# Three modulation columns in each round of the first up stage instead of two, with the loops written out

## The chip, the cores and the metric

The kernel runs on one core of a Trainium2 chip. The metric is the device time of one execution in microseconds (us), lower is better. Of several executions the median is taken.

## The reference, cut to what matters

Two transformer blocks follow each other on a sequence of 512 tokens of width 1024, all in 32-bit floats. The first block ends in a feed-forward network (FFN) with a short causal convolution; the second block is modulated by a vector that is the product of a condition and a large matrix. This is the part that the change touches:

```python
def conv_ffn(h, w_up, dw_w, dw_b, w_down):          # first block, FFN_DIM = 2816
    u = causal_dwconv(h @ w_up, dw_w) + dw_b        # width 3, w_up is 1024 x 5632
    a, v = jnp.split(u, 2, axis=-1)
    return (jax.nn.silu(a) * v) @ w_down            # w_down is 2816 x 1024

def second_block(x, c, ada_w, ada_b, ...):
    cond = jax.nn.silu(c)                           # one vector of 1024
    mod = cond @ ada_w[l] + ada_b[l]                # ada_w is 1024 x 6144
    shift_m, scale_m, gate_m, shift_f, scale_f, gate_f = jnp.split(mod[:, None, :], N_MOD, axis=-1)
    h = rms_norm_2(x, mix_norm_g[l]) * (1 + scale_m) + shift_m
    ...
```

`mod` depends on nothing in the first block, so it may be computed at any time before the second block begins. The norm at the head of the second block is the first to need it.

## The kernel before

**Tiles.** Activations lie transposed, features on 128 partitions and 512 tokens along the row. A tile is 128 output features: TensorE multiplies its weights with the activations and sums over the input features in one PSUM bank. To keep the accuracy of 32 bits each product is made of three matmuls (high x high, high x low, low x high; lines L2283 to L2285), so a tile over 1024 inputs (8 pieces of 128) is 24 matmuls of 128x512. Tiles are numbered through the whole program: the up stage of the first FFN is tiles 58 to 101 (`S_UP` = 58, 44 tiles), its down stage, called the output stage here, tiles 102 to 125 (`S_DOWN` = 102): eight output tiles, each in three parts over 8, 7 and 7 pieces, in the order part 1 of two outputs, part 2 of them, part 3 of them, then the next two outputs.

**Weights.** A weight goes through three engines before TensorE can use it. The sync engine's queue (SP) issues a load of two tiles at once, a unit of up to 1 MB, into one of two buffers `raw`; unit n holds tiles 2n and 2n+1, and `unit(n)` waits for `lo_done`, that is until both tiles that were in this buffer have been split. ScalarE (ACT) rounds a tile into `w_hi` (`hi`, L1251 in the up stage, L920 elsewhere), and GpSimd (POOL) subtracts that from `raw` into `w_lo` (`lo`, L820). There are four `w_hi` and four `w_lo`, so a tile's `hi` waits until TensorE has finished the tile four before it. PSUM banks of the up stage go round by four as well: a tile can begin when the tile four before it has been read out for good (`freed`).

**A round of the up stage** is four tiles, two features of `a` (j = 0, 1) and two of `v` (j = 2, 3); there are 11 rounds. For each tile ACT does `hi` of the tile four ahead, then a biased copy out of PSUM (L1258, which waits for the previous round's `g_lo` of the same buffer), and for `a` a SiLU (L1262). VectorE (DVE) adds the two other taps of the convolution (L1936 and L1939, "taps" below), which frees the bank. Then DVE multiplies the two halves (L1951, the products), ACT rounds the result into `g_hi` (L1265), and DVE stores the rest in `g_lo` (L1955). ACT's order behind this is fixed: `g_hi` twice, the next round's table load and dummy SiLU (L1242), the next round's `hi`.

**A modulation column** is 128 of the 6144 outputs of `cond @ ada_w`, 48 in all. SP loads its 512 KB of weights into one of two buffers (`ada_load`, L730; it waits for `ada_summed` until the column two before is done), and DVE reduces it (`ada_reduce`: one TENSOR_SCALAR at L1884, seven SCALAR_TENSOR_TENSOR at L1887 into PSUM, a transpose at L1892, a reduction at L1895). Six columns (`ADA_EARLY`) are done ahead of the up stage, 22 (`ADA_UP`) in it, two in each round: one behind the taps of j = 1 and one at the end of the round. The other 20 stand in the output stage, 16 places with one or two each. Behind them DVE gathers all columns (`ada_columns`), TensorE adds them up, and `mod` is there.

DVE, ACT, POOL and SP each work through their own instructions in the order of the program, so a wait holds up whatever stands behind it on the same engine. Both loops over rounds are hardware loops (`Fori`) on DVE and on SP.

Of the kernel before, what the change touches and what calls it, by code (L numbers as in the profile page):

```python
# [7 lines left out]
F32 = mybir.dt.float32  # L8
# [7 lines left out]
P = 128  # L16
D = 1024
T = 512
KD = D // P
# [27 lines left out]
ADA_EARLY = 6  # L47
ADA_UP = FT

# [109 lines left out]
def build(nc, a, out):  # L159
# [5 lines left out]
    with ctx:  # L165
# [546 lines left out]
        def _(sp):  # L712
# [43 lines left out]
            unit(S_UP // 2 + 3)  # L756
            w = a["ffn_w_up"][0]
            with sp.Fori(0, FT // 2 - 2) as i:
                for half in range(2):
                    n = S_UP // 2 + 4 + half  # L760
                    sp.wait_ge(lo_done, i * 4 + (2 * n - 2))
                    sp.dma_start(raw[n % 2][:, :].rearrange("p (k n) -> p k n", k=KD),
                                 k_tiles(w, 0, KD, i * 256 + (512 + half * FFN))).then_inc(raw_in[n % 2], 16)
                    n = ADA_EARLY + 2 + half
                    ada_load(n, i * 256 + n * P, i * 2 + (n - 1))
            n = ADA_EARLY + ADA_UP - 2
            for m in range(4):
                unit(S_DOWN // 2 + m)
                ada_load(n + m)
            next_ada = itertools.count(n + 4)  # L770
            for m in range(24):
                if m % 2:
                    unit((S_DOWN + 7 + m) // 2)
                for _ in range(2 if m % 4 == 2 else 1):
                    k = next(next_ada)
                    if k < NMOD * KD:
                        ada_load(k)
            for n in range((S_FH + 8) // 2, S_UP2 // 2):
                unit(n)
# [696 lines left out]
        def _(dve):  # L1476
# [440 lines left out]
            def ffn_dve(s0, second):  # L1917
# [4 lines left out]
                dve.sem_inc(g_lo_done, 2)  # L1922
                with dve.Fori(0, FT // 2) as i:
                    for j in range(4):
                        half, t = j // 2, j % 2
                        src = ps[BANK[s0 + j]]
                        if half and second:
# [12 lines left out]
                                                 in1=u[:, t, 2:T], op0=ALU.mult, op1=ALU.add).then_inc(freed["dve"], 1)  # L1940
                        if j == 1 and not second:
                            ada_reduce(ADA_EARLY, i * 16 + 16 * (ADA_EARLY // 2 + 1), i)
                    for t in range(2):
# [8 lines left out]
                    for t in range(2):  # L1952
                        k = i * 2 + t
                        dve.wait_ge(g_hi_done, i * 2 + (second * FT + t + 1))
                        dve.tensor_tensor(g_lo[:, bass.ds(k, 1), :].rearrange("p a n -> p (a n)"), uv[:, t, :],  # L1955
                                          g_hi[:, bass.ds(k, 1), :].rearrange("p a n -> p (a n)").bitcast(F32),
                                          ALU.subtract).then_inc(g_lo_done, 1)
                    if not second:
                        ada_reduce(ADA_EARLY + 1, i * 16 + 16 * (ADA_EARLY // 2 + 1), i)

# [21 lines left out]

            next_ada = itertools.count(ADA_EARLY + ADA_UP)
            for n in range(20):
                if n % 6 >= 4:
                    dve.wait_ge(tile_done, S_DOWN + n + 1)
                    residual2(n, slice(0, T)).then_inc(freed["dve"], 1)
                if n < 16:
                    for _ in range(2 if n % 4 == 2 else 1):
                        m = next(next_ada)  # L1990
                        ada_reduce(m, 16 * (m // 2 + 1))
                if n == 16:
                    ada_columns()
                if n >= 6 and n % 6 in (0, 1):
                    add_square2((n - 6) // 6 * 2 + n % 6)
# [935 lines left out]
```

## Time and profile before

| what | value |
|---|---|
| median of 3 runs | 1353.09 us (1351.69 to 1357.69) |
| span of the profiled execution | 1350.1 us, first to last instruction |
| TensorE busy | 1333.5 us, 99% of the span |
| VectorE busy | 802.3 us, 59% |
| ScalarE and GpSimd busy | 618.4 us and 619.3 us, 46% each |
| granted TensorE clock over the span | 0.999 of full speed |

No time of its own is listed for the profiled execution beside its span, which leaves out what lies before the first and behind the last instruction; the span is 3.0 us under the median of the runs. Matmuls are pipelined, so a busy row of TensorE counts overlapping instructions and can't be read as TensorE at its peak; the distance between the starts of two matmuls is the better measure. An engine that waits costs nothing as long as nobody waits for it.

### The profile page before, as it was taken

To read this page: it belongs to the slowest core of one execution; us is meant where nothing else is said; L and a number is where in the kernel's file an instruction comes from. 1 tells how busy PE (TensorE), PEld (TensorE's weight loads), DVE (VectorE), ACT (ScalarE), POOL (GpSimd) and SP (SyncE) were. 2 spreads that over 40 slices of the span, in tenths; PEclk is the share of its full clock that TensorE was granted. 3 is DMA by queue.
4 is the path that set the end of the run, shared out by engine and by line. 5 is a ranking of instruction groups with operands and counts; after the bars stand their busy time and mean duration, and the time that the engine had idled before them with its cause. 6 is when DMAs were issued, how large, how long until landed. Compare 5 with 4: busy or idle time off the path is not lost.

```text
span 1350.1 us, 21809 instructions
## 1 busy us (share of the span) xinstructions
PE 1333.5 (99%) x8014; PEld 1125.5 (83%) x8014; DVE 802.3 (59%) x1626; ACT 618.4 (46%) x1064; POOL 619.3 (46%) x334
## 2 busy tenths in 40 slices
PE   8999999999999999999999998999999999999998
PEld 7878888888998888888889976788998888888887
DVE  5898875456778676767897968714652323221222
ACT  7237566464354545453223535675453434432222
POOL 7545232126364444444544479623354444444441
PEclk9999999999999999999999999999999999999999
DMA  7931121115535444445663232122132222233221
GB/s 218 228 99 47 49 63 49 32 35 171 169 109 160 150 152 146 145 130 164 210 196 122 78 94 65 33 63 63 64 124 93 93 93 93 94 99 104 86 86 63
DMA packets 188315, 146.22 MB, mean 108 GB/s; under 512 B 21561, under 2 KB 186659, under 8 KB 188240
## 3 DMA queue, kind: packets, MB, share of 16 engines
q1 hardware_dynamic: 186528, 144.59, 34.9%
q8 instruction: 50, 0.82, 0.3%
q10 hardware_dynamic: 1200, 0.36, 0.1%
q0 software_dynamic: 512, 0.25, 0.1%
q14 instruction: 25, 0.20, 0.0%
HBM read 143.08 MB, written 2.10 MB: 108 GB/s over the span
## 4 chain that ended last, share of the span: by engine, by line
PE 91%; POOL 4%; DVE 2%; issue 1%; ACT 1%; DMA 0%; DVEq 0%; POOLq 0%; ACTq 0%
PE ps L2283 27%; PE ps L2285 27%; PE ps L2284 27%; POOL w_lo L820 2%; PE ps L2477 2%; PE ps L2533 1%; PE ps L2562 1%; POOL hg L656 1%; PE ps L2762 1%; DVE qd L2077 1%; DVE hf L2085 1%; POOL kd_odd L652 0%; PE ps L2735 0%; PE ps L2367 0%; PE ps L2806 0%
## 5 line engine op out<-in xcount | busy, mean ns | idle before, releaser
L820 POOL TENSOR_TENSOR w_lo<-raw,w_hi 128x1024 fp32r<-128x1024 f32 (+2 forms) x224 | 518.5, 2318 | 666.5 <-ACT w_hi L920 401.6
L2283 PE MATMUL ps<-h_hi,w_hi 128*128 128x512 f32 (+1 forms) x1336 | 497.2, 372 | 0.0
L2284 PE MATMUL ps<-h_lo,w_hi 128*128 128x512 f32 (+1 forms) x1336 | 493.3, 369 | 0.0
L2285 PE MATMUL ps<-h_hi,w_lo 128*128 128x512 f32 (+1 forms) x1336 | 493.0, 369 | 0.0
L2283 PEld LDWEIGHTS ps<-h_hi,w_hi 128*128 128x128 f32 x1336 | 251.8, 188 | 46.0 <-issue 4.7
L2285 PEld LDWEIGHTS ps<-h_hi,w_lo 128*128 128x128 f32 x1336 | 251.8, 188 | 42.8
L2284 PEld LDWEIGHTS ps<-h_lo,w_hi 128*128 128x128 f32 x1336 | 251.9, 189 | 40.7
L920 ACT ACTIVATE w_hi<-raw 128x1024 fp32r<-128x1024 f32 (+2 forms) x136 | 133.5, 984 | 215.3 <-PE ps L2285 194.5
L1251 ACT ACTIVATE w_hi<-raw 128x1024 fp32r<-128x1024 f32 x88 | 93.3, 1060 | 211.8 <-PE ps L2285 211.8
L2283 PE MATMUL ps<-g_hi,w_hi 128*128 128x512 f32 (+1 forms) x394 | 144.9, 368 | 0.0
L2285 PE MATMUL ps<-g_hi,w_lo 128*128 128x512 f32 (+1 forms) x394 | 144.4, 366 | 0.0
L2284 PE MATMUL ps<-g_lo,w_hi 128*128 128x512 f32 (+1 forms) x394 | 144.3, 366 | 0.0
L1887 DVE SCALAR_TENSOR_TENSOR ps<-ada,cond,ps 128x128 f32<-128x128 f32 x336 | 119.6, 356 | 12.0
L2283 PEld LDWEIGHTS ps<-g_hi,w_hi 128*128 128x128 f32 x394 | 74.3, 189 | 12.2
L2284 PEld LDWEIGHTS ps<-g_lo,w_hi 128*128 128x128 f32 x394 | 74.3, 189 | 12.1
L2285 PEld LDWEIGHTS ps<-g_hi,w_lo 128*128 128x128 f32 x394 | 74.3, 189 | 12.0
L1936 DVE SCALAR_TENSOR_TENSOR sq<-ps,small,sq 128x511 f32<-128x511 f32 x44 | 33.0, 750 | 78.1 <-ACT sq L1258 74.8
L2208 DVE SCALAR_TENSOR_TENSOR xT<-ps,small,xT 128x256 f32<-128x256 f32 (+1 forms) x22 | 13.3, 604 | 106.1 <-PE ps L2285 106.1
L1655 DVE SCALAR_TENSOR_TENSOR ps<-z,small,ps 128x512 f32<-128x512 f32 x106 | 70.4, 754 | 0.0
L1930 DVE TENSOR_TENSOR hn<-ps,sq 128x512 f32<-128x512 f32 x22 | 15.2, 691 | 85.9 <-ACT sq L1262 85.9
L1122 ACT ACTIVATE sc<-sc,stat 128x128 f32<-128x128 f32 (+3 forms) x64 | 35.5, 557 | 26.7 <-DVE stat L1668 26.5
L1806 DVE COPY pT<-ps 128x128 f32<-128x128 f32 (+3 forms) x32 | 15.7, 490 | 48.1 <-PE ps L2533 27.0
(373 smaller groups left out, 1703.1 us busy)
## 6 DMA issues: line engine op xcount, KB each, us to landing
ada<-in_ada_w SPq DMA_DIRECT2D x48, 512.0 KB, 3.8
raw<-in_ffn_w_up SPq DMA_DIRECT2D x22, 1024.0 KB, 4.9
raw<-in_w_up SPq DMA_DIRECT2D x22, 1024.0 KB, 4.9
raw<-in_w_in SPq DMA_DIRECT2D x21, 1024.0 KB, 5.1
raw<-in_ffn_w_down SPq DMA_DIRECT2D x8, 896.0 KB, 5.9
raw<-in_w_down SPq DMA_DIRECT2D x8, 896.0 KB, 4.6
raw<-in_w_in SPq DMA_DIRECT2D x16, 256.0 KB, 3.7
raw<-in_w_out SPq DMA_DIRECT2D x4, 1024.0 KB, 5.2
```

The lines of the kernel that those rows point to most:

```text
L820: pool.tensor_tensor(w_lo[slot % 4][:, 0:nk, :], part[:, :, slot % 2 * P:(slot % 2 + 1) * P], w_hi[slot % 4][:, 0:nk, :].bitcast(F32), ALU ...
L920: act.activation(w_hi[s % 4][:, 0:nk, :], part[:, :, s % 2 * P:(s % 2 + 1) * P], ACT.Copy).then_inc(hi_done, 1)
L1122: act.activation(x, x, ACT.Exp, scale=-1.0, bias=stat[:, 2 * (j % 2) + g:2 * (j % 2) + g + 1], accum_out=stat[:, 4 + 2 * (j % 2) + g:5 + 2 ...
L1251: act.activation(w_hi[s % 4][:, :, :], part[:, :, s % 2 * P:(s % 2 + 1) * P], ACT.Copy).then_inc(hi_done, 1)
L1655: ins = dve.scalar_tensor_tensor(out=out, in0=src, scalar=w, in1=was, op0=ALU.mult, op1=ALU.add)
L1806: dve.tensor_copy(pT[:, m % 2, 1, 0:L2], ps[7][:, 0:L2]).then_inc(pw_copied, 1)
L1887: dve.scalar_tensor_tensor(out=acc, in0=src, scalar=c, in1=acc, op0=ALU.mult, op1=ALU.add).then_inc(ada_scaled, 1)
L1936: dve.scalar_tensor_tensor(out=u[:, t, 1:T], in0=src[:, 0:T - 1], scalar=col(wname, m + wide), in1=u[:, t, 1:T], op0=ALU.mult, op1=ALU.add ...
L2283: pe.matmul(out_ap, w, x, start=first, stop=False, **kw)
L2284: pe.matmul(out_ap, w, xl, start=False, stop=False, **kw)
L2285: return pe.matmul(out_ap, wl, x, start=False, stop=last, **kw)
L2477: ins = pe.matmul(ps[4 + g][:, 0:L], queries[i][g][part][:, t * P:(t + 1) * P], keys[b][g][:, 0:L], start=part == 0, stop=part == 1)
```

## The change

A round of the first up stage now reduces three columns: one behind the taps of j = 1, one behind the taps of j = 3 (ahead of the products), one at the end. `ADA_UP` becomes 33, and nine columns are left for the output stage, one in each of its first nine places. The loops over rounds of DVE (first FFN only; the second keeps its hardware loop) and of SP are written out, which turns waits that were computed in registers into constants. On SP each round's order is now column, unit, column, unit, column; in the output stage's first units, one or two columns stand ahead of each unit instead of behind it.

```diff
@@ -45,7 +45,7 @@
 S_OUT2, S_UP2, S_DOWN2, S_END = 148, 156, 200, 224
 
 ADA_EARLY = 6
-ADA_UP = FT
+ADA_UP = 3 * (FT // 2)
 
 
 ALL = LEVELS + [128, 256]
@@ -754,27 +754,23 @@
                 unit(S_UP // 2 + n)
                 ada_load(2 * n + 3)
             unit(S_UP // 2 + 3)
-            w = a["ffn_w_up"][0]
-            with sp.Fori(0, FT // 2 - 2) as i:
-                for half in range(2):
-                    n = S_UP // 2 + 4 + half
-                    sp.wait_ge(lo_done, i * 4 + (2 * n - 2))
-                    sp.dma_start(raw[n % 2][:, :].rearrange("p (k n) -> p k n", k=KD),
-                                 k_tiles(w, 0, KD, i * 256 + (512 + half * FFN))).then_inc(raw_in[n % 2], 16)
-                    n = ADA_EARLY + 2 + half
-                    ada_load(n, i * 256 + n * P, i * 2 + (n - 1))
-            n = ADA_EARLY + ADA_UP - 2
+            next_ada = itertools.count(ADA_EARLY + 2)
+            for i in range(FT // 2 - 2):
+                ada_load(next(next_ada))
+                unit(S_UP // 2 + 4 + 2 * i)
+                ada_load(next(next_ada))
+                unit(S_UP // 2 + 5 + 2 * i)
+                ada_load(next(next_ada))
             for m in range(4):
+                ada_load(next(next_ada))
+                if m % 2:
+                    ada_load(next(next_ada))
                 unit(S_DOWN // 2 + m)
-                ada_load(n + m)
-            next_ada = itertools.count(n + 4)
-            for m in range(24):
-                if m % 2:
-                    unit((S_DOWN + 7 + m) // 2)
-                for _ in range(2 if m % 4 == 2 else 1):
-                    k = next(next_ada)
+            for n in range(S_DOWN // 2 + 4, (S_FH + 8) // 2):
+                for k in (next(next_ada), next(next_ada)):
                     if k < NMOD * KD:
                         ada_load(k)
+                unit(n)
             for n in range((S_FH + 8) // 2, S_UP2 // 2):
                 unit(n)
             w = a["w_up_2"][0]
@@ -1920,7 +1916,13 @@
                 wide = FT if second else 2 * FT
                 per = 2 if second else 4
                 dve.sem_inc(g_lo_done, 2)
-                with dve.Fori(0, FT // 2) as i:
+                def column(m):
+                    ada_reduce(ADA_EARLY + m, 16 * ((ADA_EARLY + m) // 2 + 1))
+
+                def at(k):
+                    return bass.ds(k, 1) if second else slice(k, k + 1)
+
+                def one_round(i):
                     for j in range(4):
                         half, t = j // 2, j % 2
                         src = ps[BANK[s0 + j]]
@@ -1938,8 +1940,8 @@
                         dve.wait_ge(tap1_done, n)
                         dve.scalar_tensor_tensor(out=u[:, t, 2:T], in0=src[:, 0:T - 2], scalar=col(wname, m),
                                                  in1=u[:, t, 2:T], op0=ALU.mult, op1=ALU.add).then_inc(freed["dve"], 1)
-                        if j == 1 and not second:
-                            ada_reduce(ADA_EARLY, i * 16 + 16 * (ADA_EARLY // 2 + 1), i)
+                        if j % 2 and not second:
+                            column(3 * i + j // 2)
                     for t in range(2):
                         if second:
 
@@ -1952,11 +1954,18 @@
                     for t in range(2):
                         k = i * 2 + t
                         dve.wait_ge(g_hi_done, i * 2 + (second * FT + t + 1))
-                        dve.tensor_tensor(g_lo[:, bass.ds(k, 1), :].rearrange("p a n -> p (a n)"), uv[:, t, :],
-                                          g_hi[:, bass.ds(k, 1), :].rearrange("p a n -> p (a n)").bitcast(F32),
+                        dve.tensor_tensor(g_lo[:, at(k), :].rearrange("p a n -> p (a n)"), uv[:, t, :],
+                                          g_hi[:, at(k), :].rearrange("p a n -> p (a n)").bitcast(F32),
                                           ALU.subtract).then_inc(g_lo_done, 1)
                     if not second:
-                        ada_reduce(ADA_EARLY + 1, i * 16 + 16 * (ADA_EARLY // 2 + 1), i)
+                        column(3 * i + 2)
+
+                if second:
+                    with dve.Fori(0, FT // 2) as i:
+                        one_round(i)
+                else:
+                    for i in range(FT // 2):
+                        one_round(i)
 
             ffn_dve(S_UP, 0)
             gain_squared = stat[:, 56:56 + KD]
@@ -1980,16 +1989,14 @@
                 dve.scalar_tensor_tensor(out=sq[:, 0, cols], in0=src, scalar=g, in1=sq[:, 0, cols],
                                          op0=ALU.mult, op1=ALU.add).then_inc(sums_added, 1)
 
-            next_ada = itertools.count(ADA_EARLY + ADA_UP)
             for n in range(20):
                 if n % 6 >= 4:
                     dve.wait_ge(tile_done, S_DOWN + n + 1)
                     residual2(n, slice(0, T)).then_inc(freed["dve"], 1)
-                if n < 16:
-                    for _ in range(2 if n % 4 == 2 else 1):
-                        m = next(next_ada)
-                        ada_reduce(m, 16 * (m // 2 + 1))
-                if n == 16:
+                m = ADA_EARLY + ADA_UP + n
+                if m < NMOD * KD:
+                    ada_reduce(m, 16 * (m // 2 + 1))
+                if m == NMOD * KD:
                     ada_columns()
                 if n >= 6 and n % 6 in (0, 1):
                     add_square2((n - 6) // 6 * 2 + n % 6)
```

On DVE this is a round before, in the loop, from the taps of j = 0; the register instructions that compute waits are left out (`sq` is the buffer of `a`, `hn` that of `v`, `ada_130` and `ada_131` are the two column buffers, `biased` is ACT's copy).

```order
L1936 SCALAR_TENSOR_TENSOR sq<-ps,small,sq 128x511
...
L1884 TENSOR_SCALAR ps<-ada_130,cond 128x128 [waits ada_in0]
...
L1936 SCALAR_TENSOR_TENSOR hn<-ps,small,hn 128x511
...
L1950 REGISTER_ALU [waits silu_done]
L1951 TENSOR_TENSOR hn<-hn,sq 128x512 [waits freed_by_dve]
...
L1955 TENSOR_TENSOR g_lo<-hn,g_hi 128x512
L1884 TENSOR_SCALAR ps<-ada_131,cond 128x128 [waits ada_in1,ada_scaled]
...
L1923 COMPARE_AND_BRANCH
```

And this is the same place now, from the last taps (j = 3) of one round to the first taps of the next.

```order
L1938 SCALAR_TENSOR_TENSOR hn<-ps,small,hn 128x511 [waits biased]
L1941 SCALAR_TENSOR_TENSOR hn<-ps,small,hn 128x510 [waits tap1_done]
L1880 TENSOR_SCALAR ps<-ada_131,cond 128x128 [waits ada_in1,ada_scaled]
L1883 SCALAR_TENSOR_TENSOR ps<-ada_131,cond,ps 128x128 [waits ada_scaled] x7
L1888 STREAM_TRANSPOSE ps<-ps 128x128 [waits ada_summed,ada_scaled]
L1891 TENSOR_REDUCE ps<-ps 128x4 [waits ada_scaled]
L1953 TENSOR_TENSOR hn<-hn,sq 128x512 [waits freed_by_dve,silu_done] x2
L1957 TENSOR_TENSOR g_lo<-hn,g_hi 128x512 [waits g_hi_done] x2
L1880 TENSOR_SCALAR ps<-ada_130,cond 128x128 [waits ada_in0,ada_scaled]
...
L1938 SCALAR_TENSOR_TENSOR sq<-ps,small,sq 128x511 [waits biased]
```

A whole column now stands between the last taps and the products, and the branch and its register instructions are gone.

On SP these are the loads from the up stage's last to the fifth of the output stage, before (`raw` from `in_ffn_w_down` are the units 51 to 55):

```order
L720 DMA raw_50<-in_ffn_w_down 128x8x256 [waits lo_done]
L730 DMA ada_130<-in_ada_w 128x8x128 [waits ada_summed]
L720 DMA raw_49<-in_ffn_w_down 128x7x256 [waits lo_done]
L730 DMA ada_131<-in_ada_w 128x8x128 [waits ada_summed]
L720 DMA raw_50<-in_ffn_w_down 128x7x256 [waits lo_done]
L730 DMA ada_130<-in_ada_w 128x8x128 [waits ada_summed]
L720 DMA raw_49<-in_ffn_w_down 128x8x256 [waits lo_done]
L730 DMA ada_131<-in_ada_w 128x8x128 [waits ada_summed]
```

And this is the same place now, to unit 54:

```order
L730 DMA ada_131<-in_ada_w 128x8x128 [waits ada_summed]
L720 DMA raw_50<-in_ffn_w_down 128x8x256 [waits lo_done]
L730 DMA ada_130<-in_ada_w 128x8x128 [waits ada_summed]
L730 DMA ada_131<-in_ada_w 128x8x128 [waits ada_summed]
L720 DMA raw_49<-in_ffn_w_down 128x7x256 [waits lo_done]
L730 DMA ada_130<-in_ada_w 128x8x128 [waits ada_summed]
L720 DMA raw_50<-in_ffn_w_down 128x7x256 [waits lo_done]
L730 DMA ada_131<-in_ada_w 128x8x128 [waits ada_summed]
L730 DMA ada_130<-in_ada_w 128x8x128 [waits ada_summed]
L720 DMA raw_49<-in_ffn_w_down 128x8x256 [waits lo_done]
```

Each unit of the output stage now stands behind loads that wait for columns of DVE, where before it waited for POOL's `lo` with at most one column's load between two units.

## Rows read from the trace of the kernel before

**Rows 1.** Stretches; busy us (instructions) of PE, PEld, DVE, ACT, POOL; clock, DMA share, GB/s.
```profile
392.00:623.00 231.00, 231.00 (x1055) 192.77 (x1054) 162.80 (x342) 115.42 (x154) 105.00 (x44) 1.00 0.45 142
623.00:700.00 77.00, 77.00 (x341) 63.75 (x340) 67.72 (x187) 18.84 (x22) 40.68 (x44) 1.00 0.66 203
...
770.00:860.00 90.00, 83.14 (x1001) 63.89 (x1000) 69.58 (x95) 41.88 (x102) 78.01 (x29) 1.00 0.29 83
```

**Rows 2.** TensorE in order of time; start, duration, line, operation.
```profile
400.64 0.40 PE L2283 MATMUL ps<-h_hi,w_hi 128*128 128x512 f32 x1
...
618.04 0.39 PE L2285 MATMUL ps<-h_hi,w_lo 128*128 128x512 f32 x1
618.27 0.39 PE L2283 MATMUL ps<-g_hi,w_hi 128*128 128x512 f32 x1
```

**Rows 3.** Waits of TensorE's weight loads, 370 to 770 us, the whole answer.
```profile
PEld ps L2595 <- issue: 0.4, 1, 0.4
PEld ps L2657 <- DVE sq L1980: 0.4, 1, 0.4
```

**Rows 4.** VectorE in order of time, a steady round; in brackets the idle time before.
```profile
555.06 0.75 DVE L1936 SCALAR_TENSOR_TENSOR hn<-ps,small,hn 128x511 f32<-128x511 f32 x1 [3.63 <-ACT hn L1258]
...
556.62 1.28 DVE L1951 TENSOR_TENSOR hn<-hn,sq 128x512 f32<-128x512 f32 x2
558.23 1.30 DVE L1955 TENSOR_TENSOR g_lo<-hn,g_hi 128x512 f32 x2 [0.32 <-ACT g_hi L1265]
559.44 0.35 DVE L1884 TENSOR_SCALAR ps<-ada,cond 128x128 f32<-128x128 f32 x1
...
563.79 0.75 DVE L1936 SCALAR_TENSOR_TENSOR sq<-ps,small,sq 128x511 f32<-128x511 f32 x1 [0.36 <-issue]
...
565.95 0.75 DVE L1936 SCALAR_TENSOR_TENSOR sq<-ps,small,sq 128x511 f32<-128x511 f32 x1 [0.49 <-ACT sq L1258]
...
567.51 0.35 DVE L1884 TENSOR_SCALAR ps<-ada,cond 128x128 f32<-128x128 f32 x1
...
571.45 0.75 DVE L1936 SCALAR_TENSOR_TENSOR hn<-ps,small,hn 128x511 f32<-128x511 f32 x1
...
576.82 0.75 DVE L1936 SCALAR_TENSOR_TENSOR hn<-ps,small,hn 128x511 f32<-128x511 f32 x1 [3.63 <-ACT hn L1258]
```

**Rows 5.** VectorE in the output stage: two columns, one behind the other.
```profile
681.50 0.35 DVE L1884 TENSOR_SCALAR ps<-ada,cond 128x128 f32<-128x128 f32 x1
...
685.20 0.34 DVE L1884 TENSOR_SCALAR ps<-ada,cond 128x128 f32<-128x128 f32 x1
```

**Rows 6.** ScalarE in order of time, the same steady round.
```profile
574.95 1.06 ACT L1251 ACTIVATE w_hi<-raw 128x1024 fp32r<-128x1024 f32 x1 [3.19 <-PE ps L2285]
...
579.20 1.24 ACT L1265 ACTIVATE g_hi<-hn 128x512 f32 x2 [2.00 <-DVE hn L1951]
580.45 1.28 ACT L1242 ACT_TABLE_LOAD   x1
...
581.85 1.04 ACT L1251 ACTIVATE w_hi<-raw 128x1024 fp32r<-128x1024 f32 x1
```

**Rows 7.** GpSimd in order of time, the same steady round.
```profile
576.09 2.41 POOL L820 TENSOR_TENSOR w_lo<-raw,w_hi 128x1024 fp32r<-128x1024 f32 x1 [3.04 <-ACT w_hi L1251]
582.97 2.40 POOL L820 TENSOR_TENSOR w_lo<-raw,w_hi 128x1024 fp32r<-128x1024 f32 x1 [4.48 <-ACT w_hi L1251]
```

**Rows 8.** VectorE, the last taps of the first round.
```profile
405.63 0.74 DVE L1936 SCALAR_TENSOR_TENSOR hn<-ps,small,hn 128x511 f32<-128x511 f32 x1
```

**Rows 9.** Loads issued from 623 to 725 us; count, KB each, median us to landing.
```profile
raw<-in_ffn_w_down SPq DMA_DIRECT2D x2, 1024.0 KB, 7.1
```

**Rows 10.** One line of VectorE, first FFN, then second; ns min/median/max, first and last start.
```profile
L1955 DVE TENSOR_TENSOR g_lo<-hn,g_hi x22: 683/690/693, 408.8 to 624.1; 128x512 f32 x22
...
L1955 DVE TENSOR_TENSOR g_lo<-hn,g_hi x22: 677/868/2326, 1005.2 to 1223.8; 128x512 f32 x22
```

**Rows 11.** The chain that ended last, in order of time, one of its pieces.
```profile
761.33 2.42 POOL w_lo L820
```

## The prediction

> **What bounds the kernel now.** I read the busy time by stretches first. From 392 to 623 us, which is nearly the whole up stage, TensorE is busy in every microsecond, and so it is from 623 to 700; only from 770 to 860 does it lack 6.86 of 90 us [rows 1]. Busy time of overlapping matmuls proves little by itself, so I looked at the starts: 618.04 and 618.27, 0.227 us apart at a row of 0.39 us [rows 2]. At that pace a tile of 24 matmuls takes 5.44 us and a round of four tiles 21.76. Forty full tiles before the first matmul on `g` at 618.27 would begin at 618.27 - 40 x 5.44 = 400.6, and the first full tile does begin at 400.64 [rows 2]: in forty tiles TensorE has lost nothing. The wait view says the same. From 370 to 770 us TensorE's matmuls waited for nobody, and its weight loads twice for 0.4 us [rows 3]. So the stages that the change touches run at TensorE's pace, with at most 0.8 us in them to win, and what DVE does there is off the path until it is late for somebody. The question is only whether three columns in a round make it late.
>
> **DVE's round.** In steady state the last taps start at 555.06 and again at 576.82 [rows 4], 21.76 us apart, TensorE's round exactly. In that round DVE waits 3.63 us for ACT's copy of j = 3 and 0.49 us for that of j = 1 [rows 4]; the rest, 21.76 - 4.12 = 17.64 us, I count as used. A column in the loop takes from 567.51 to 571.45, 3.94 us, and the one at the end 3.99 us up to the 0.36 us of loop overhead [rows 4]. The same column in code without a loop takes 685.20 - 681.50 = 3.70 us [rows 5]. The edits in turn:
>
> Added, one column: 3.70 us in straight code. Removed, the loop's share: 0.24 and 0.29 us on the two columns and 0.36 us of overhead. The new round is 17.64 + 3.70 - 0.89 = 20.45 us. If writing out brings nothing, it is 17.64 + 3.94 = 21.58 us. Both are under 21.76. I take the first, since the added instructions are the same ones as in [rows 5] with constant waits; the second is the upper bound. The cover is thin, 1.3 us in each round of 21.76 (0.2 by the upper bound), and where it is gone, every microsecond above costs one in each of 11 rounds.
>
> **Who waits for a DVE that works later in the round.** With the times of [rows 4]: the last taps still start at 555.06 and end at 556.62; the new column ends at 560.3; the products (1.28) at 561.6; `g_lo` (0.32 wait, 1.21 for two) at 563.1; the third column at 566.8; taps of j = 0 and 1 (1.6 each) at 568.4 and 570.0; a column at 573.7; taps of j = 2 at 575.3; and then DVE waits for ACT's copy until 576.82 as before. The round closes with 1.5 us to spare. The deadlines: ACT's `hi` at 574.95 was let go by the end of tile j = 3 [rows 6], so at about 574.95 TensorE needs the bank of j = 0, and the others every 5.44 us. They are free at 568.4, 570.0, 575.3 and 578.4, against 574.95, 580.4, 585.8 and 591.3: 6.5 us or more in hand. ACT's `g_hi` moves 3.7 us later, and the next round's `hi` of j = 0 behind it from 560.1 to 563.8 (21.76 us before its 581.85 [rows 6], plus 3.7). `lo` of 2.4 us then ends at 567.3, and TensorE wants that tile at 574.95.
>
> **The first round** starts late, since DVE comes from the norm: its last taps start at 405.63 [rows 8]. From there 1.55 + 3.70 + 1.28 + 0.32 + 1.21 + 3.70 + 1.6 brings the second round's first taps to an end at 419.0. The bank is that of the tile that began at 400.64, and it is needed at 400.64 + 21.76 = 422.4. Spare 3.4 us, the smallest of any bank, and growing by 1.3 in each later round until the wait for ACT is back.
>
> **SP's queue.** A column's load waits until the column two before is summed, and now units stand behind such loads. In a round the unit for the next round's j = 0 and 1 goes out when the j = 1 column is done, at 573.7, and its `hi` follows near 585.5 (581.85 [rows 6] + 3.7). With 7.1 us to landing, the slowest median that I have [rows 9], it is there at 581. Traffic in the up stage rises by one load of 512 KB in about 3 MB a round, from 142 to some 166 GB/s; from 623 to 700 the queues moved 203 [rows 1]. The tightest place is unit 54, tiles 108 and 109, early in the output stage: it now stands behind a load that waits for the last column of the last round. I put that column's end at 633.6: the late unit 52 holds the last round's copies by about 2 us, taps end near 623.3, then column, products, `g_hi`, `g_lo`, column. Issue 633.9, landing 641.0, `hi` and `lo` 3.5 us more: 644.5. TensorE reaches tile 108 after two tiles of 5.44 and four of 4.76 us (21 matmuls) from 618.27: 648.2. Spare 3.7 us. I take nothing for it; the upper bound is a load that takes twice as long, 7.1 - 3.7 = 3.4 us, and at most one or two units later meet the same, so 0 to 5 us.
>
> **Output stage.** DVE loses eleven columns there, 41 us of a stretch in which it was busy 67.72 of 77 us [rows 1]. Nobody waited for it there, so this is worth 0. What it may free is the 0.4 us at L2595 (the sum of the modulation parts) [rows 3]; the other 0.4 us, at L2657, hangs on the second half's residual, which comes behind TensorE's own last tile. I take 0, bound -0.4.
>
> **Sum.** 1350.1 + 0 + 0 + 0 us of span; the runs' median lies 3.0 us above the profiled span. I predict 1353.1 us, no change.
>
> **Rivals.**
>
> *Late units.* As above, TensorE waits once or twice in the output stage: +1 to +5 us, 1354 to 1358. For it speaks that units now stand behind DVE; against it the spare of 3.7 us at the tightest place.
>
> *VectorE collides with GpSimd.* In the first FFN the 22 `g_lo` take 683 to 693 ns; in the second, same shape and line, up to 2326 [rows 10], 1.64 us more. Today the products start at 578.38 (556.62 + 21.76) as `lo` ends (576.09 + 2.41), and the next `lo` starts at 582.97 [rows 4, 7]; the new column pushes products and `g_lo` 3.7 us later. If both pairs met a `lo`, a round would grow by 3.3 to 23.7 us, 2.0 over TensorE's, and 11 rounds less the 3.4 in hand make +18 us: 1371. By the upper price of a column it is 21.58 + 3.3 = 24.9, 3.1 over, +31: 1384. It decides from 1.3 us more in a round. Against it: the next `lo` comes behind ACT's `hi`, which comes behind `g_hi` twice, a table load of 1.28 us and the dummy SiLU [rows 6], so it moves 3.7 us as well, and the `lo` of j = 3 ends before the column does. The window shifts as a whole.
>
> The Trainium skill, "SBUF — State Buffer", section "Who interferes with whom", says that a DVE instruction with two SBUF inputs contends with a GpSimd instruction that reads SBUF, and that one of them blocks fully; products, `g_lo` and `lo` are of these kinds. The trace agrees by the 2326 against 690 ns. By that rule the taps and columns, which read PSUM for one input, don't collide wherever they stand, and the rival above holds only if the window closes.
>
> *The output stage was held by DVE after all.* If the 6.86 us that TensorE lacks from 770 to 860 came from a DVE late with its columns, they would be won: 1346.2. Against it: the chain that ended last runs over POOL's `lo` from 761.33 on [rows 11] and not over DVE's columns, which all lie ahead of TensorE's last tiles of the output stage.
>
> **How the numbers follow.** No change by the sum 0.84; late units 0.10; collisions 0.03; a gain 0.03. What a measurement of this kernel can tell from no change is about 0.5%, 6.8 us. The first two cases are inside it, but for a small part of late units that repeat in the up stage (0.02): same 0.92, slower 0.05, faster 0.03. The range: 1.4 below the median lies the lowest run shown, and 0.4 may be won, so 1351 less a rest for a span shorter by chance, 1350; above, 5 us of late units on 1353.1, 1358. It leaves out the collisions and the gain.
>
> **What would show it.** The up stage still ends near 618.3, with starts 0.227 us apart and no wait of TensorE from 392 to 623. DVE's wait before the last taps shrinks from 3.63 to about 1.5 us and the round stays 21.76. The three columns take 3.7 us each; `g_lo` stays near 690 ns. ACT's `g_hi` and the `hi` behind it start 3.7 us later in the round. Units 52 to 54 are issued when a column ends and no longer when a `lo` ends, and `hi` waits for a load there, but TensorE doesn't. DVE stands idle for some 40 us of the output stage. The prediction is wrong if DVE's wait before the last taps is gone in most rounds, if `g_lo` or the products take 2 us, or if TensorE has a wait between 400 and 725.

## The result, and the profile after

The changed kernel takes 1355.49 us in the median of 14 runs (1354.05 to 1357.99), the kernel before 1353.41 in 14 runs beside it (1351.58 to 1357.69). The ratio is 1.0017, with a 95% interval from 1.0009 to 1.0025: a loss of about 2 us, inside the 0.5% that I had called no change, and inside the range, but real. The profiled span is 1355.1 us against 1350.1. In every run that lists both, the time is 1.7 or 1.8 us above the span, so the profiled execution of the kernel before was one of its quick ones, near 1351.8, and that of the changed kernel, 1356.86, one of its longer ones. One execution, of the kernel of run 6, took 2695.06 us, twice what its other four took, and is left out of the times below.

Lines below 1940 or so have moved by a few: `lo` is L816 now, ACT's `hi` L1247 (up stage) and L916, its copy L1254, `g_hi` L1261, a column L1880 to L1891, the taps L1938 and L1941, products L1953, `g_lo` L1957, the matmuls L2290 to L2292.

The stretches of the kernel after, in the columns of [rows 1]:

```profile
392.00:623.00 231.00, 229.63 (x1047) 191.35 (x1046) 194.56 (x444) 113.69 (x153) 104.71 (x44) 1.00 0.52 165
623.00:700.00 77.00, 77.00 (x341) 63.75 (x341) 48.20 (x125) 18.24 (x21) 41.82 (x44) 1.00 0.51 163
830.00:870.00 40.00, 37.59 (x467) 28.44 (x457) 31.27 (x54) 21.81 (x65) 30.36 (x12) 0.87 0.11 33
```

DVE does some 32 us more in the up stage and 20 less from 623 to 700, and the traffic rose to 165 GB/s, close to the 166 of the forecast. But TensorE, which had no idle microsecond from 392 to 623, now has 1.37. By the sign that the prediction set for itself, a wait of TensorE between 400 and 725, it was wrong here, though its time and its verdict held. The waits of TensorE's weight loads from 380 to 770 us say where; beside the two of [rows 3] there is one more:

```profile
PEld ps L2290 <- POOL w_lo L816: 1.8, 1, 1.8
PEld ps L2602 <- issue: 0.4, 1, 0.4
PEld ps L2664 <- DVE sq L1989: 0.3, 1, 0.3
```

DVE's steady round, the counterpart of [rows 4], does not explain it:

```profile
554.69 0.75 DVE L1938 SCALAR_TENSOR_TENSOR hn<-ps,small,hn 128x511 f32<-128x511 f32 x1 [2.12 <-ACT hn L1254]
...
556.14 0.35 DVE L1880 TENSOR_SCALAR ps<-ada,cond 128x128 f32<-128x128 f32 x1
...
559.83 1.28 DVE L1953 TENSOR_TENSOR hn<-hn,sq 128x512 f32<-128x512 f32 x2
561.31 1.29 DVE L1957 TENSOR_TENSOR g_lo<-hn,g_hi 128x512 fp32r<-128x512 f32 x2 [0.20 <-ACT g_hi L1261]
562.52 0.35 DVE L1880 TENSOR_SCALAR ps<-ada,cond 128x128 f32<-128x128 f32 x1
...
566.22 0.74 DVE L1938 SCALAR_TENSOR_TENSOR sq<-ps,small,sq 128x511 f32<-128x511 f32 x1
...
572.80 0.74 DVE L1938 SCALAR_TENSOR_TENSOR hn<-ps,small,hn 128x511 f32<-128x511 f32 x1
...
576.45 0.75 DVE L1938 SCALAR_TENSOR_TENSOR hn<-ps,small,hn 128x511 f32<-128x511 f32 x1 [2.12 <-ACT hn L1254]
```

The round is 21.76 us, columns take 3.69 and 3.70 (559.83 - 556.14, 566.22 - 562.52), and DVE still waits 2.12 us. The loss stands at the end of the last round. The timeline from there, rows of SP's queue, ACT, DVE, POOL and TensorE:

```profile
603.47 6.76 SPq L730 DMA_DIRECT2D ada<-in_ada_w  x2
610.27 0.58 SPq L720 DMA_DIRECT2D raw<-in_ffn_w_down  x1
...
616.14 1.06 ACT L1247 ACTIVATE w_hi<-raw 128x1024 fp32r<-128x1024 f32 x1 [5.99 <-DMA raw<-in_ffn_w_down]
...
617.11 0.76 ACT L1254 ACTIVATE hn<-ps,small 128x512 f32<-128x512 f32 x1
617.28 4.26 POOL L816 TENSOR_TENSOR w_lo<-raw,w_hi 128x896 fp32r<-128x896 f32 x2 [4.54 <-ACT w_hi L1247]
...
617.78 0.39 PE L2292 MATMUL ps<-h_hi,w_lo 128*128 128x512 f32 x1
617.90 0.75 DVE L1938 SCALAR_TENSOR_TENSOR hn<-ps,small,hn 128x511 f32<-128x511 f32 x1 [1.49 <-ACT hn L1254]
...
618.68 0.75 DVE L1941 SCALAR_TENSOR_TENSOR hn<-ps,small,hn 128x510 f32<-128x510 f32 x1
...
619.54 0.47 PE L2290 MATMUL ps<-g_hi,w_hi 128*128 128x512 f32 x1 [1.36 <-POOL w_lo L816]
```

The last `h` matmul starts at 617.78, and at a pace of 0.227 us the first `g` matmul, of tile 102, would start at 618.01. It starts at 619.54: 1.53 us lost. Read backwards: the last round's taps of j = 2 end at 619.43, after waiting 1.49 us for ACT's copy; ACT did that copy behind `hi` of tile 104, and waited 5.99 us with it for unit 52; SP issued this unit at 610.27, behind two column loads. In the kernel before the unit was issued at 600.28, no `hi` of this chain waited for a load, and the same taps ended at 616.71:

```profile
600.28 0.37 SPq L720 DMA_DIRECT2D raw<-in_ffn_w_down  x1
...
615.96 0.75 DVE L1939 SCALAR_TENSOR_TENSOR hn<-ps,small,hn 128x510 f32<-128x510 f32 x1 [0.25 <-DVE hn L1936]
```

The wait view names `lo` of tile 104, whose first half of the 4.26 us ends at about 619.4 as well. That gives the first question for the experiments: `lo`, or the bank that the taps free? Tile 102 uses bank 0, and so did tile 100, which is j = 2 of the last round.

### The profile page after: what moved, and what is told of

Read it like the earlier page. It is cut to its first block, busy times and chain, and to the rows that moved or that the text cites. A ratio compares the mean times of both kernels' runs of the same rounds, so it can differ in the third digit from the quotient of the medians.

```text
span 1355.1 us, 21252 instructions
## 1 busy us (share of the span) xinstructions
PE 1338.0 (99%) x8014; PEld 1128.7 (83%) x8014; DVE 801.6 (59%) x1626; ACT 617.3 (46%) x1064; POOL 619.0 (46%) x334
## 4 chain that ended last, share of the span: by engine, by line
PE 89%; POOL 5%; DVE 3%; issue 1%; ACT 1%; DMA 1%; DVEq 0%; ACTq 0%; POOLq 0%
PE ps L2290 27%; PE ps L2291 26%; PE ps L2292 26%; POOL w_lo L816 3%; PE ps L2484 2%; PE ps L2540 1%; PE ps L2569 1%; POOL hg L656 1%; PE ps L2769 1%; DVE qd L2084 1%; DVE hf L2092 1%; POOL kd_odd L652 0%; DMA raw<-in_ffn_w_down 0%; PE ps L2742 0%; PE ps L2374 0%
## 5 line engine op out<-in xcount | busy, mean ns | idle before, releaser
L816 POOL TENSOR_TENSOR w_lo<-raw,w_hi 128x1024 fp32r<-128x1024 f32 (+2 forms) x224 | 517.6, 2316 | 668.9 <-ACT w_hi L916 403.6
L2290 PE MATMUL ps<-h_hi,w_hi 128*128 128x512 f32 (+1 forms) x1336 | 498.3, 373 | 0.0
L2292 PE MATMUL ps<-h_hi,w_lo 128*128 128x512 f32 (+1 forms) x1336 | 494.0, 370 | 0.0
L2290 PEld LDWEIGHTS ps<-h_hi,w_hi 128*128 128x128 f32 x1336 | 252.4, 189 | 46.5 <-issue 5.2
L2292 PEld LDWEIGHTS ps<-h_hi,w_lo 128*128 128x128 f32 x1336 | 252.4, 189 | 42.8
L916 ACT ACTIVATE w_hi<-raw 128x1024 fp32r<-128x1024 f32 (+2 forms) x136 | 133.6, 984 | 242.8 <-PE ps L2292 221.4
L1247 ACT ACTIVATE w_hi<-raw 128x1024 fp32r<-128x1024 f32 x88 | 93.0, 1057 | 179.3 <-PE ps L2292 173.3
L2290 PE MATMUL ps<-g_hi,w_hi 128*128 128x512 f32 (+1 forms) x394 | 145.0, 368 | 1.4 <-POOL w_lo L816 1.4
L2292 PE MATMUL ps<-g_hi,w_lo 128*128 128x512 f32 (+1 forms) x394 | 144.4, 366 | 0.0
L2290 PEld LDWEIGHTS ps<-g_hi,w_hi 128*128 128x128 f32 x394 | 74.3, 189 | 14.0 <-POOL w_lo L816 1.8
L2292 PEld LDWEIGHTS ps<-g_hi,w_lo 128*128 128x128 f32 x394 | 74.3, 188 | 12.2
L1938 DVE SCALAR_TENSOR_TENSOR sq<-ps,small,sq 128x511 f32<-128x511 f32 x44 | 32.8, 746 | 69.9 <-ACT sq L1254 69.8
L1261 ACT ACTIVATE g_hi<-hn 128x512 f32 x44 | 27.4, 633 | 66.5 <-DVE hn L1953 62.3
```

The lines of the kernel that those rows point to most:

```text
L816: pool.tensor_tensor(w_lo[slot % 4][:, 0:nk, :], part[:, :, slot % 2 * P:(slot % 2 + 1) * P], w_hi[slot % 4][:, 0:nk, :].bitcast(F32), ALU ...
L916: act.activation(w_hi[s % 4][:, 0:nk, :], part[:, :, s % 2 * P:(s % 2 + 1) * P], ACT.Copy).then_inc(hi_done, 1)
L1247: act.activation(w_hi[s % 4][:, :, :], part[:, :, s % 2 * P:(s % 2 + 1) * P], ACT.Copy).then_inc(hi_done, 1)
L1261: act.activation(g_hi[:, bass.ds(i * 2 + t, 1), :].rearrange("p a n -> p (a n)"), uv[:, t, :], ACT.Copy).then_inc(g_hi_done, 1)
L1938: dve.scalar_tensor_tensor(out=u[:, t, 1:T], in0=src[:, 0:T - 1], scalar=col(wname, m + wide), in1=u[:, t, 1:T], op0=ALU.mult, op1=ALU.add ...
L2290: pe.matmul(out_ap, w, x, start=first, stop=False, **kw)
```

## The experiments

All times are medians; each ratio is to runs of the kernel before on the same chip (1353.3 to 1353.5 us in each group).

**1. The unit ahead of its column loads, in the first four units of the output stage.**

```diff
             for m in range(4):
+                unit(S_DOWN // 2 + m)
                 ada_load(next(next_ada))
                 if m % 2:
                     ada_load(next(next_ada))
-                unit(S_DOWN // 2 + m)
```

> The first four units of the output stage are issued ahead of their columns again, as before the change; three columns a round and the written-out loops stay. Theory (a bank freed late behind a late unit 52): unit 52 goes out near 600 us instead of 610.27, no hi of the last round waits for it, TensorE begins the output stage without a wait, 1.5 us less than the changed kernel, so about 1354.0 us or 1.0004 of the kernel before. Rival (the written-out code or the fuller rounds cost the time all along the up stage): stays at about 1355.5, 1.0017.

1353.98 us, 1.0004 (0.9995 to 1.0013). The same places in its timeline:

```profile
600.26 0.37 SPq L720 DMA_DIRECT2D raw<-in_ffn_w_down  x1
...
612.99 1.06 ACT L1247 ACTIVATE w_hi<-raw 128x1024 fp32r<-128x1024 f32 x1 [2.62 <-PE ps L2292]
...
616.54 0.74 DVE L1938 SCALAR_TENSOR_TENSOR hn<-ps,small,hn 128x511 f32<-128x511 f32 x1
617.32 0.75 DVE L1941 SCALAR_TENSOR_TENSOR hn<-ps,small,hn 128x510 f32<-128x510 f32 x1
...
618.24 0.40 PE L2290 MATMUL ps<-g_hi,w_hi 128*128 128x512 f32 x1
```

`hi` waits for TensorE again and not for a load, and TensorE goes on at its pace. So the late unit costs the 1.5 us. But the taps end at 618.07 and TensorE needs the bank at 618.24: the third column alone has used up all but 0.17 us of a spare of 1.56 (in the kernel before these taps end at 616.71, and the matmul starts at 618.27).

**2. Bank 4 for tiles 102, 104 and 106, everything else as changed.**

```diff
             bank[s] = (n // 6 * 2 + n % 2) % 4
+            if s < S_FH and n in (0, 2, 4):
+                bank[s] = 4
```

> The first output feature tile of the output stage (tiles 102, 104, 106) sums in bank 4 instead of bank 0; all loads as in the changed kernel. Theory: unit 52 is as late as in the changed kernel (issue 610.3, hi of tile 104 waits some 6 us for it), but TensorE no longer waits at its first output tile, since what it waited for was bank 0, held by tile 100 until VectorE's taps of j = 2; about 1354.0 us. Rival (it waited for GpSimd's lo, as the wait view says): the wait of 1.4 us stays and the time is 1355.5.

1353.98 us, 1.0005 (0.9996 to 1.0014). The timeline (its lines are two further down than those after):

```profile
610.79 0.58 SPq L722 DMA_DIRECT2D raw<-in_ffn_w_down  x1
...
616.33 1.06 ACT L1249 ACTIVATE w_hi<-raw 128x1024 fp32r<-128x1024 f32 x1 [5.66 <-DMA raw<-in_ffn_w_down]
...
617.47 2.14 POOL L818 TENSOR_TENSOR w_lo<-raw,w_hi 128x896 fp32r<-128x896 f32 x1 [4.23 <-ACT w_hi L1249]
...
618.30 0.39 PE L2294 MATMUL ps<-h_hi,w_lo 128*128 128x512 f32 x1
618.52 0.39 PE L2292 MATMUL ps<-g_hi,w_hi 128*128 128x512 f32 x1
...
618.88 0.75 DVE L1943 SCALAR_TENSOR_TENSOR hn<-ps,small,hn 128x510 f32<-128x510 f32 x1
```

The unit, `hi`, `lo` and the taps are as late as in the changed kernel, and TensorE starts tile 102 before `lo` or the taps have ended. That decides it: the wait is for the bank, and the wait view named the wrong releaser, one that ends at nearly the same time.

**3. Two columns a round again, in the order of before, but with both loops written out.**

```diff
-ADA_UP = 3 * (FT // 2)
+ADA_UP = FT
...
-                        if j % 2 and not second:
-                            column(3 * i + j // 2)
+                        if j == 1 and not second:
+                            column(2 * i)
...
-                        column(3 * i + 2)
+                        column(2 * i + 1)
```

> Loops written out on VectorE and the sync engine, but two columns a round and 20 in the output stage, in the order of the kernel before. Theory: no wait of TensorE, the time of the kernel before, 1353.4 us within 0.5. Rival (writing out costs, by code loading or otherwise): 1354.5 to 1355.5, part or all of what the changed kernel lost.

1353.75 us, 1.0001 (0.9992 to 1.001), and no wait of TensorE in the up stage. Written-out loops alone cost and bring nothing that these medians can tell.

**4. Unit 52 behind one more column load.**

```diff
                 ada_load(next(next_ada))
-                if m % 2:
+                for _ in range((1, 3, 0, 2)[m]):
                     ada_load(next(next_ada))
```

> As the changed kernel, but unit 52 stands behind three columns' loads instead of two, so it waits also for the j = 1 column of the last round, which ends near 616.4 instead of 610.2 us. Theory: issue 6.2 us later, hi of tile 104, the copy of j = 2 and its taps 6 us later, and TensorE's wait at its first output tile grows from 1.5 to about 7.5 us: 1361.5 us. Rival (the loss is not in this chain): 1355.5.

1365.81 us, 1.0089 (1.0073 to 1.0104). The timeline:

```profile
616.86 1.19 SPq L720 DMA_DIRECT2D raw<-in_ffn_w_down  x2
...
623.35 1.06 ACT L1246 ACTIVATE w_hi<-raw 128x1024 fp32r<-128x1024 f32 x1 [13.20 <-DMA raw<-in_ffn_w_down]
...
625.89 0.75 DVE L1940 SCALAR_TENSOR_TENSOR hn<-ps,small,hn 128x510 f32<-128x510 f32 x1
...
626.75 0.77 PE L2289 MATMUL ps<-g_hi,w_hi 128*128 128x512 f32 x1 [8.56 <-POOL w_lo L815]
```

The chain is the same, and TensorE again starts 0.1 us behind the taps. The loss is 626.75 - 618.02 = 8.73 us, 7.2 more than after. The runs lose some 3 us beyond that; in the trace 2.3 of them are lost by the stage's last matmul on `g` (751.34 against 741.84 after, 9.5 us later), at a lower clock (last section).

**5, 6 and 8. How much more VectorE work the round can hide.** On the kernel of run 1, five and ten more instructions of 0.38 us at the end of each round of the first FFN.

```diff
                         column(3 * i + 2)
+                        for _ in range(5):
+                            link(dve.tensor_scalar(ps[5][:, 2 * P:3 * P], ident[:, :], cond[:, 0:1], None, ALU.mult))
```

> Base is the kernel with the units ahead of their column loads. Five more VectorE instructions of about 0.38 us stand at the end of each round of the first FFN (a scaled copy of the identity into unused columns of a PSUM bank, which nothing reads): 1.9 us a round. Theory (what VectorE does in a round is off the path up to the 2.12 us that it waits before the last taps): time unchanged, 1354 us within 2, the wait before the last taps falls to about 0.2 us, the round stays at 21.76 us. Rival (the deadline is earlier than the last taps, at the bank of j = 0 or at ScalarE's copies behind g_hi, so that any delay of the first taps is paid): 11 x up to 1.9 us, 1360 to 1375 us.

> As the run with five, but ten such instructions: 3.8 us a round, 1.7 over the measured wait of 2.12 us. Theory: VectorE becomes the bound of the up stage; its round is 23.4 us. Of 11 x 1.7 = 18.7 us the spare of the bank of j = 0 (5.6 us, of which the instructions themselves take 3.8) gives back 1.8: about +17, 1371 us, and more if the clock falls in gaps of TensorE. The wait before the last taps is gone in most rounds. Rival (VectorE's work is not what sets the round's end even then): no change, 1354 us.

Five: 1356.58 us, 1.0019 (1.0007 to 1.0031). My expectation of no change fell, and the place is instructive:

```profile
618.13 0.39 PE L2294 MATMUL ps<-h_hi,w_lo 128*128 128x512 f32 x1
...
619.39 0.75 DVE L1941 SCALAR_TENSOR_TENSOR hn<-ps,small,hn 128x510 f32<-128x510 f32 x1
...
620.24 0.47 PE L2292 MATMUL ps<-g_hi,w_hi 128*128 128x512 f32 x1 [1.72 <-issue]
```

Unit 52 is in time here, and still TensorE waits 1.7 us for the taps of j = 2, which end at 620.14, and nowhere else in the up stage. DVE's wait stands behind these taps, before those of j = 3, so it hides nothing for them: they are late by the whole 1.9 us, and bank 0 at the stage's end had 0.17 to spare. In the other rounds the five were hidden; before the last taps DVE waits 0.18 us.

Ten: 1376.70 us in the median of four runs (1376.88 with the fifth), 1.0172 (1.0148 to 1.0196). Run 8 is the same kernel again, for its trace.

> The kernel with ten more instructions a round once more, unchanged, for a trace at its usual time of 1376.9 us. VectorE does not wait before the last taps in most rounds, its round is about 23.4 us instead of 21.76, and TensorE waits once in most rounds for taps of j = 0 or for ScalarE's copies behind g_hi; the up stage ends 17 to 20 us later than without them.

1378.83 us (two runs), 1.0184 (1.0164 to 1.0205). TensorE's waits from 380 to 760 us:

```profile
PE ps L2292 <- DVE sq L1941: 10.4, 8, 1.4
PE ps L2292 <- issue: 8.0, 1, 8.0
```

DVE sets the pace now. Its round goes from one tap of j = 2 to the next in 23.44 us:

```profile
567.21 0.74 DVE L1938 SCALAR_TENSOR_TENSOR hn<-ps,small,hn 128x511 f32<-128x511 f32 x1
...
590.65 0.74 DVE L1938 SCALAR_TENSOR_TENSOR hn<-ps,small,hn 128x511 f32<-128x511 f32 x1
```

Eight rounds wait 1.3 us each in the mean for the taps of j = 0, and bank 0 at the stage's end pays 8.0 (the taps of j = 2 end at 639.05, TensorE goes on at 639.15): the lateness that the banks of the round still absorbed falls due there at once. I had expected +17 us from this and forgot that place. Against run 1 the trace is 25.9 us longer (1376.7 against 1350.8). The first matmul on `g` comes 20.9 us later (639.15 against 618.24), of which 18.4 are listed as waits; 2.0 more are lost by the stage's last one (763.33 against 740.44), where the clock is 0.77 from 632 to 640 and 0.69 from 640 to 645, and 2.8 behind 877, where it is 0.89 from 870 to 900.

**7. Five more, with bank 4** (the edits of runs 5 and 2 together).

> The kernel with five more instructions a round, and the output stage's tiles 0, 2 and 4 in bank 4 instead of bank 0. With five more, the taps of j = 2 of the last round ended at 620.14 us and TensorE went on at 620.24, 1.7 us late; no other wait of TensorE was in the up stage. Theory (bank 0 at the stage's end is the only deadline that five more miss): no wait of TensorE in the up stage nor after it, 1354 us within 1. Rival (taps late by 1.9 us are also late for another reader of g, or VectorE's fuller round costs elsewhere): the wait of 1.7 us stays in part, 1355.5 to 1357.

1354.29 us, 1.0003 (0.9993 to 1.0012), and no wait of TensorE from 380 to 800 us:

```profile
618.12 0.39 PE L2294 MATMUL ps<-g_hi,w_hi 128*128 128x512 f32 x1
...
619.15 0.75 DVE L1943 SCALAR_TENSOR_TENSOR hn<-ps,small,hn 128x510 f32<-128x510 f32 x1
```

The same 1.9 us of work a round that cost 1.7 us cost nothing once bank 0 was out of the way. The theory that this bank is the only deadline missed held here.

**9 and 10. A rest of half a microsecond.** Runs 1, 2 and 7 have no wait left and still stand 0.5 to 1.0 us above before, at the edge of what they can tell. In their profiles the time from the start of DVE's last instruction to the span's end is 5.6 to 5.7 us (5.7 after); before it was 1350.1 - 1345.04 = 5.1. In run 3 it is 6.0. So I wrote out one loop at a time in the kernel before, with two columns: `sp.Fori` alone, then `dve.Fori` alone.

> The kernel before with only the sync engine's loop over the up stage written out: the same loads in the same order, two columns a round, VectorE's loop kept. In all kernels with both loops written out, 5.6 to 6.1 us lie between the start of VectorE's last instruction and the end of the span, against 5.1 in the kernel before. Theory (the rest of some 0.6 us that the unit order and the bank do not explain is paid behind the last instruction, for the loop that is written out): if it is the sync engine's, 5.6 us or more here and +0.6 us, 1354.0; if it is VectorE's, 5.1 us and no change, 1353.4. Rival (the rest is chance between executions): 5.1 us here and in the run with VectorE's loop alone written out.

> The kernel before with only VectorE's loop over the up stage written out, two columns a round, the sync engine's loop kept. Theory: if the rest of some 0.6 us is VectorE's, 5.6 us or more from the start of its last instruction to the end of the span, and 1354.0 us; if it is the sync engine's, 5.1 us and 1353.4. Rival (chance): 5.1 us in both. In the up stage a column takes 3.70 us and a pair of taps 1.44, and VectorE waits more than 3.63 us before the last taps, some 5 to 6 us, with TensorE's pace unchanged.

SP alone: 1353.74 us, 1.0005 (0.9996 to 1.0015). VectorE alone: 1354.76, 1.0013 (1.0003 to 1.0022). The last instruction of DVE, under the head line with the span, for SP alone:

```profile
core 0 of [0], span 1353.6 us
...
1347.89 1.41 DVE L2246 TENSOR_SCALAR y_out<-ps,stat 128x512 f32<-128x512 f32 x2
```

and for VectorE alone:

```profile
core 0 of [0], span 1351.5 us
...
1346.38 1.41 DVE L2264 TENSOR_SCALAR y_out<-ps,stat 128x512 f32<-128x512 f32 x2
```

5.7 and 5.1 us: the longer end goes with SP's written-out loop, in one trace of each kernel. The quickest runs agree: with SP's loop written out and no wait in the up stage (runs 1, 2, 3, 7 and 9) they stand 0.6 to 0.8 us above the quickest of the kernel before beside them. What the 0.6 us at the end are was not tried.

VectorE alone comes out at +1.5 us with the short end and without a wait in the up stage. Its trace shows where it loses 1.3 us: ahead of the up stage, whose first full tile begins at 401.92 us in place of 400.64. In the first 20 us the clock is 0.91, the column before the last two, and it is 1.00 there in the traces of all the other kernels:

```profile
0.00:20.00 20.00, 16.27 (x82) 14.06 (x83) 12.16 (x25) 16.34 (x27) 15.96 (x28) 0.91 0.76 246
```

Whether its other runs lose the same there, no trace shows, and nothing here says that the written-out loop causes it. In the round itself a column takes 3.70 us and a pair of taps 1.45, as expected, but DVE waits 3.91 us before the last taps, not 5 to 6: the rest went into a wait of 1.30 before the second taps of `a` and one of 0.2 before the taps of j = 2.

SP alone has a wait that nobody expected, in the output stage with its 20 columns:

```profile
699.11 2.88 DVE L1975 SCALAR_TENSOR_TENSOR sq<-hn,stat,sq 128x512 f32<-128x512 f32 x1
...
720.93 0.37 DVE L1897 TENSOR_REDUCE stacked<-ident 128x32 f32<-128x128 f32 x1
...
721.36 0.29 PE L2590 MATMUL ps<-ada_parts,stacked 128*32 128x48 f32 x8 [2.65 <-DVE stacked L1897]
```

Two instructions of L1975 took 2.88 and 2.61 us instead of 0.75, each while a `lo` ran (from 698.60 and from 705.97). That is 4.0 of the 5.5 us by which the gather of the columns (L1897) starts later than in run 3 (715.44), and TensorE waited 2.65 us for it. In the kernel before the gather ended at 716.64 us, and TensorE used it at 719.00: 2.4 us in hand. In the changed kernel, with nine columns there, it ended at 670.90.

## Why the forecast held, and which step failed

- **VectorE's round** was right. I forecast 20.45 us of work and a wait of 1.5; it is 21.76 - 2.12 = 19.64. Most of the 0.8 us came with the written-out loop, whose gain I had credited to the columns alone: a pair of taps takes 1.44 us in place of 1.6 (566.22 to 572.80, less a column of 3.69, is 2.89 for two), and DVE waits 0.20 for `g_hi` in place of 0.32. Run 10, with VectorE's loop alone written out and two columns, has 1.45 and 0.20.
- **Cover of the round** was right but misread. I took DVE's wait before the last taps as the cover for the whole round. Runs 5 and 7 show what it covers: the taps of j = 3 and what comes behind them. The taps of j = 0 to 2 are covered by their banks' deadlines only.
- **The bank deadlines** are the step that failed. "6.5 us or more in hand" holds where the next user of a bank comes four tiles later. At the stage's end it does not: tile 102 takes bank 0 from tile 100, with one tile of 5.44 us between. In the times of the forecast's own steady round, that bank is free at 575.3 and at the border is needed at 574.95 in place of 585.8, so it was 0.35 us late even before the late unit; measured, it had 0.17 us to spare without the late unit (run 1) and cost 1.53 us with it. I had the late unit 52 ("holds the last round's copies by about 2 us, taps end near 623.3") and followed it only to unit 54, which I called "the tightest place". Unit 54 was fine: issued at 632.10 (633.9 forecast), `hi` at 639.17, and TensorE did not wait there.
- **The sum's term** for late units was 0 with a bound of 5, the rival's +1 to +5 at a chance of 0.10. It measured 1.53 us in the trace; without it (runs 1 and 2) the median is 1.5 lower. So the rival happened, at another place than the one I priced. With the 0.6 us at the program's end it makes 2.1 us, as much as lies between the medians, but that these two make up the medians is not shown: run 3 has the long end at +0.3 us, and run 10 the short one at +1.5. That the time stayed in the range was in part luck: the same hole, one column load deeper, costs 8.73 us in run 4, whose 1365.81 us lie far outside it.
- **The profiled spans** differ by 5.0 us: 1.4 by 855 us, 0.7 at the program's end, and 2.9 behind 855, where the clock falls (last section). That stretch is not the change's: run 3 with two columns has it too, run 1 with three has not.
- **Collisions of VectorE and GpSimd** did not come in the round: the 20 `g_lo` that lie between 392 and 623 us take 689 ns in the mean, the 20 products 683. The Trainium skill, "SBUF — State Buffer", section "Who interferes with whom", says that a VectorE instruction with two SBUF inputs contends with a GpSimd instruction that reads SBUF. The trace agrees where the two met, in the output stage: L1989, which reads `hn` and `sq`, takes 2.61 us instead of 0.75 at 680.90, with a `lo` running from 680.79.
- **The output stage** gave nothing, as forecast: DVE had 20 us less to do there by 700 and 18 less from 700 to 770, and TensorE's waits at L2602 and L2664 stayed at 0.4 and 0.3. "Nobody waited for it there" was right of the trace I had, but with 2.4 us in hand at the gather. Run 9 shows that twenty columns there can be late, and the changed kernel has 49 us in hand (670.90 against 720.39). What this is worth over many executions was not measured.

No kernel here beats the one before. The change without its wait is run 1, which the interval can't tell from before.

## What to carry to other kernels

A bank's deadline is set by its next user, and at the border of two stages that user can come much sooner than in the steady round: list the first tiles of the next stage with their banks before calling a few microseconds of lateness free. An engine's wait covers only what stands behind it in its own order. When a wait view names a releaser that ends at the same moment as another, change one of the two and see whether the wait goes with it.

## What the runs showed of the hardware

**The clock after a gap.** In run 4 TensorE stood for 8.6 us, and then ran at a lower clock, which the stretch from 626 to 632 us shows in the column before the last two:

```profile
626.00:632.00 6.00, 5.25 (x13) 4.22 (x14) 5.08 (x12) 1.73 (x3) 2.68 (x2) 0.53 0.00 0
```

0.53 is close to the lower of its two levels, 1.2 GHz. Matmuls started 0.43 us apart until 631.6 and 0.227 from 631.9 on. Some twelve matmuls at 0.2 us more make 2.4 us, most of the 3 that the wait alone leaves unexplained. In run 8 the clock reads 0.77 and 0.69 around and behind the gap of 8.0 us as well. The gaps of 1.5 and 1.7 us in the changed kernel and in run 5 were followed by full clock up to 700.

**A fall of the clock that comes and goes.** Between 800 and 870 us, outside the change, the kernel before and run 1 wait twice with TensorE, 0.9 to 1.0 and 1.3 to 1.5 us, and hold a clock of 1.00 from 830 to 870. After and in runs 2 to 5, 7, 9 and 10 it waits once, 2.5 or 2.6 us for `kd_odd`, and the clock there is 0.87 to 0.98. What that costs differs: from TensorE's wait near 855 us to the second FFN's first matmul on `g` it takes 368.7 us after and 368.8 in run 3, where the clock from 855 to 865 is 0.66 and 0.83, and 365.8 before and in runs 1 and 10, where it is 1.00. Both kinds come with two columns and with three. Run 8, where this place lies over 20 us later, has the two short waits and still 0.89 from 870 to 900, so the length of the wait is not the whole of it. What decides was not tried.
